# A two-layer hybrid decoder on one core: earlier first loads for the down stages, other orders in the q, k, v and gate stages, and another bank for the last level of a triangular inverse

**Trace summary.** One profiled execution on the slowest core, in us unless ns is written; L12 is line 12 of the kernel. 1 busy time (PEld: TensorE's weight loads), 2 busy tenths in 40 slices (PEclk: granted clock), 3 DMA queues, 4 the chain that ended last, 5 costly groups with the idle time before them and its releaser, 6 DMA issues. The chain is left out here.

```text
span 2830.5 us, 45339 instructions
## 1 busy us (share of the span) xinstructions
PE 2733.1 (97%) x17635; PEld 2303.7 (81%) x17635; DVE 2111.0 (75%) x3262; ACT 1288.4 (46%) x2294; POOL 344.1 (12%) x273
## 2 busy tenths in 40 slices
PE   9999988999999999999999998899999999999998
PEld 7888877888888888878878886788888888888786
DVE  6644455684799999888889884356548999998878
ACT  5333245752454444443446753566543544444332
POOL 0000075240100000000000001356511000000001
PEclk9999999999999999999999999999999999999999
DMA  4333252515322222295222423532042122223752
GB/s 181 119 112 111 82 201 74 144 55 183 123 78 92 83 87 90 75 353 171 101 83 97 164 85 113 192 103 92 18 157 107 59 90 82 90 79 133 290 188 84
DMA packets 163502, 341.21 MB, mean 121 GB/s; under 512 B 35616, under 2 KB 69600, under 8 KB 152672
## 3 DMA queue, kind: packets, MB, share of 16 engines
q1 hardware_dynamic: 144720, 323.64, 32.4%
q10 hardware_dynamic: 18576, 14.75, 1.7%
HBM read 254.27 MB, written 84.05 MB: 120 GB/s over the span
## 5 line engine op out<-in xcount | busy, mean ns | idle before, releaser
L2248 POOL TENSOR_TENSOR ffn_down_rstd<-ffn_down_rstd,ffn_down_power 128x1 f32<-128x1 f32 x15 | 14.9, 993 | 1273.4 <-DVE ffn_down_rstd L2186 1273.4
L844 DVE TENSOR_TENSOR even_in_w_lo<-even_in_raw_left,even_in_w_hi 128x512 fp32r<-128x512 f32 x80 | 49.9, 686 | 88.1 <-ACT even_in_w_hi L769 88.1
L727 PE MATMUL even_in_acc<-even_in_w_hi,even_x_hi 128*128 128x512 f32 x256 | 99.6, 389 | 0.0
L728 PE MATMUL even_in_acc<-even_in_w_lo,even_x_hi 128*128 128x512 f32 x256 | 99.6, 389 | 0.0
L729 PE MATMUL even_in_acc<-even_in_w_hi,even_x_lo 128*128 128x512 f32 x256 | 99.6, 389 | 0.0
L3736 DVE SCALAR_TENSOR_TENSOR even_mixed<-even_mixed,odd_qkv_taps 128x1023 f32<-128x1023 f32 (+2 forms) x72 | 92.1, 1281 | 4.9 <-ACT even_mixed L3570 3.2
L3219 DVE CUSTOM_DVE_ANT_0 dil_probs<-dil_bank,dil_mask 128x128 f32<-128x128 f32 (+1 forms) x192 | 56.0, 347 | 38.3 <-PE dil_bank L3129 33.4
L729 PE MATMUL even_in_acc<-even_in_w_hi,even_in_s_lo 128*128 128x512 f32 x192 | 74.7, 389 | 0.0
L727 PE MATMUL even_in_acc<-even_in_w_hi,even_in_s_hi 128*128 128x512 f32 x192 | 74.7, 389 | 0.0
L728 PE MATMUL even_in_acc<-even_in_w_lo,even_in_s_hi 128*128 128x512 f32 x192 | 74.7, 389 | 0.0
L3179 ACT ACTIVATE dil_probs<-dil_probs,dil_neg_peak 128x128 f32<-128x128 f32 (+1 forms) x192 | 70.7, 442 | 4.2 <-DVE dil_neg_peak L3224 4.1
(11 more groups left out here) (815 smaller groups left out, 9275.6 us busy)
## 6 DMA issues: line engine op xcount, KB each, us to landing
ffn_w_raw<-in_ffn_up SPq DMA_DIRECT2D x42, 1024.0 KB, 4.8
even_mixed<-in_ffn_down SPq DMA_DIRECT2D x28, 512.0 KB, 4.0
odd_mixed<-in_ffn_down SPq DMA_DIRECT2D x28, 512.0 KB, 3.8
hp<-even_in_stage SPq DMA_DIRECT2D x13, 1024.0 KB, 4.2
even_out_w_raw<-in_ev_w_out SPq DMA_DIRECT2D x22, 512.0 KB, 3.6
hidden<-even_mixed SPq DMA_DIRECT2D x22, 512.0 KB, 2.6
ffn_w_raw<-in_od_w_qkv SPq DMA_DIRECT2D x11, 1024.0 KB, 5.6
hidden<-odd_mixed SPq DMA_DIRECT2D x22, 512.0 KB, 2.6
```

Of the source, the lines that this page charges most:

```text
L727: pe.matmul(to, hi[:, tok], wh, start=(opens and k == 0), stop=False, skip_group_check=not opens)
L728: pe.matmul(to, hi[:, tok], wl, start=False, stop=False, skip_group_check=not opens)
L844: dve.tensor_tensor(w_lo[:, p % 2, k], source(i)[:, k], f32(w_hi[:, p % 2, k]), ALU.subtract).then_inc(lo_ready, 1)
```

**Starting point.**

| what | before |
|---|---|
| time, median of 3 (lowest to highest) | 2833.2 us (2829.39 to 2836.89) |
| the profiled execution's own time | 2832.31 us |
| its span in the profile | 2830.5 us |
| TensorE matmul (PE) busy | 2733.1 us, 97% |
| VectorE (DVE) busy | 2111.0 us, 75% |
| ScalarE (ACT) busy | 1288.4 us, 46% |
| GpSimd (POOL) busy | 344.1 us, 12% |
| mean granted TensorE clock | 0.994 |

**Reference program.**

```python
def _odd_mixer(x, w_in, conv_w, a_log, dt_bias, norm_w, w_out):
    hproj = x @ w_in
    qkv = jax.nn.silu(_causal_dwconv(hproj[..., :3 * GDN_W], conv_w))
    gate = hproj[..., 3 * GDN_W:4 * GDN_W]
    ...
    o = _rms(_gated_delta_rule(q, k, v, beta, g)) * norm_w.astype(F32)
    o = (_merge(o) * jax.nn.silu(gate.astype(F32))).astype(x.dtype)
    return o @ w_out

def _gated_delta_rule(q, k, v, beta, g):
    ...
    a_mat = jnp.eye(c, dtype=F32) + jnp.where(strict, jnp.einsum('bhnid,bhnjd->bhnij', kb, k) * decay, 0.0)
    rhs = jnp.concatenate([v * beta[..., None], kb * jnp.exp(gc)[..., None]], -1)
    sol = lax.linalg.triangular_solve(a_mat, rhs, left_side=True, lower=True, unit_diagonal=True)
    ...

def _conv_ffn(x, w_up, conv_w, conv_b, w_down):
    hproj = _causal_dwconv(x @ w_up, conv_w) + conv_b
    gate, val = hproj[..., :D_FF], hproj[..., D_FF:]
    return (jax.nn.silu(gate) * val) @ w_down
```

**Patch.**

- Up stages, last round: their sync queue now also issues four row loads, two more weight loads and two ring loads that the down stage used to issue after the barrier between the stages; the tiles lie in memory that is free by then. The store of the last hidden rows stands behind them in the queue.
- Down stage: the last tiles' `finish` comes one tile later on VectorE, and the split of the next stage's first weights after the second of them.
- q, k, v stage: the 22 dummy transposes (`keep_busy`) ahead of the first product are gone, the first difference and the first split come ahead of the silus on ScalarE and ahead of the second `other_taps` on VectorE, and two transposes of tiles move behind later products.
- Gate stage: VectorE reads the chunk sums out of PSUM ahead of the second low split; TensorE waits for that reading one product tile later.
- Delta rule: the last level's products go to the bank half of `e_ps` (banks 0 and 1) and no longer wait for the copy of the next tile's first `x`; that wait moves to `new_values`. On VectorE `x_blk` is joined before `xt_blk`, and `decayed_queries(n + 1, 1)` follows the last join. Half of the filler `qk(n + 1, 1)` moves behind level 5's products.

```diff
 # OpeningWeights, OpeningRows
+    def load_ring(self, sp):
+        KH = KF // 2
+        for q, k in enumerate((KH, 0)):
+            sp.dma_start(self.ring[q], self.w[:, k:k + 2, HALF:2 * HALF]).then_inc(self.ring_in[q], 16)
...
+    def load_kept(self, sp):
+        for j in range(4):
+            cut = slice(2 * j, 2 * j + 2)
+            sp.dma_start(self.kept[:, cut], self.dram[:, cut, HALF:SEQ]).then_inc(self.kept_in[j], 16)
 # ffn_up, sync
             rows.load(sp)
+            following.load_ring(sp)
+            sp.wait_ge(prod_done, ORDER * (W - 1) + 2)
+            for j in range(2):
+                following.load(sp, j)
             for s in range(2):
-                sp.wait_ge(prod_done, ORDER * (W - 1) + 2 + s)
-                following.load(sp, s)
+                sp.wait_ge(h_stored[s], 64)
+            sp.wait_ge(prod_done, ORDER * (W - 1) + 3)
+            rows.load_kept(sp)
+            sp.wait_ge(prod_done, ORDER * (W - 1) + 4)
+            for j in range(2, 4):
+                following.load(sp, j)
             store_h(sp, KF - 2)
 # project_blocks, sync
-            for j in range(2, BLOCKS):
+            for j in range(4, BLOCKS):
                 load_a_kept(j)
                 load_w_kept(j)
             for j in range(2):
-                load_a_kept(j)
                 load_a(0, j)
-                load_ring(2 * j)
-                load_ring(2 * j + 1)
-                load_w_kept(j)
+                if j > 0:
+                    load_ring(2 * j)
+                    load_ring(2 * j + 1)
 # conv_tokens, TensorE
-                if m > 0 or i > 0:
-                    pe.wait_ge(lo_done, ORDER * m + i + 1)
+                pe.wait_ge(lo_done, ORDER * m + i + 1)
...
-                if m == 0 and i == 0:
-                    keep_busy(pe, result(0, 0)[:, 0:P], ident, 22)
-                    pe.wait_ge(lo_done, 1)
 # conv_tokens, ScalarE
-            for g in range(2):
-                silu(g)
-            evict(1, 0)
             act.wait_ge(early_done, 1)
             for k in range(KH):
                 first_difference_hi(k)
-            for i in range(3):
+            silu(0)
+            split_hi(0, 0)
+            evict(1, 0)
+            for i in range(1, 3):
                 split_hi(0, i)
-            evict(1, 1)
+            take_rows(0)
             for i in range(3, ORDER):
                 split_hi(0, i)
-            take_rows(0)
+            silu(1)
+            evict(1, 1)
 # conv_tokens, VectorE
-            for g in range(2):
-                other_taps(g)
+            other_taps(0)
             for k in range(KH):
                 first_difference_lo(k)
             split_lo(0, 0)
             add_sources(0)
-            for i in range(1, ORDER):
+            for i in range(1, 3):
+                split_lo(0, i)
+            other_taps(1)
+            for i in range(3, ORDER):
                 split_lo(0, i)
 # project_gate and project_decay
+                    if p == 1 and t == 2:
+                        other.run("pe_last", pe)
...
+            other.run("dve_read", dve)
             split_lo(2)
             other.run("dve_late", dve)
+            add(0)
+            split_lo(3)
...
-            add(0)
-            split_lo(3)
...
+    def wait_read(pe):
         pe.wait_ge(d_step, 22)
 # delta_rule, TensorE
             def first_x(m):
                 pe.wait_ge(start_done, m + 1)
                 if m > 0:
                     pe.wait_ge(x_joined, JV * m)
+                    pe.wait_ge(xt_done, LV * m - 2)
...
-                if l == LEVELS and n + 1 < TT:
-                    pe.wait_ge(x_copied, 2 * (n + 1) + q + 1)
...
-                        mm = pe.matmul(d_ps[q][low, h % HG], t_m[high, h], xt_blk[high, s, h], start=True, stop=True)
+                        mm = pe.matmul(last_ps[q][low, h % HG], t_m[high, h], xt_blk[high, s, h], start=True, stop=True)
 # new_values
+                if n + 1 < TT:
+                    pe.wait_ge(x_copied, 2 * (n + 1) + q + 1)
 # order of the levels
                     if l == 5 and more:
-                        qk(n + 1, 1)
+                        qk_opens(n + 1, 1)
+                        qk_heads(n + 1, 1, slice(0, HG // 2))
                     if l == LEVELS and more:
                         first_x(n + 1)
                     for q in range(2):
                         products_x(n, l, q)
+                    if l == 5 and more:
+                        qk_heads(n + 1, 1, slice(HG // 2, HG)).then_inc(qk_done, 1)
 # delta_rule, VectorE
+                    dve.tensor_tensor(group(x_blk, q), group(x_blk, q), e_ps[q], ALU.subtract).then_inc(x_joined, 1)
                     dve.tensor_tensor(group(xt_blk[:, s], q), group(xt_blk[:, s], q), d_ps[q], ALU.subtract).then_inc(xt_done, 1)
-                    dve.tensor_tensor(group(x_blk, q), group(x_blk, q), e_ps[q], ALU.subtract).then_inc(x_joined, 1)
...
+                    for q in range(2):
+                        join(n, l, q)
                     if l == LEVELS and more:
                         decayed_queries(n + 1, 1)
-                    for q in range(2):
-                        join(n, l, q)
```

More of the change, by code:

```diff
@@ L155, in __init__, with place, load, split_hi @@
     def __init__(self, top, name, place, w):
-        self.hi, self.lo, self.raw = (part.rearrange("p (k n) -> p k n", n=HALF) for part in place)
+        self.hi, self.lo = (part.rearrange("p (k n) -> p k n", n=HALF) for part in place[:2])
         self.w = w
-        self.w_in = [top.sem(f"{name}_w_open{s}") for s in range(2)]
+        self.kept_in = [top.sem(f"{name}_w_kept_in{j}") for j in range(4)]
+        self.ring_in = [top.sem(f"{name}_w_ring_in{e}") for e in (6, 7)]
         self.w_hi_done, self.w_lo_done = top.sem(f"{name}_w_hi_done"), top.sem(f"{name}_w_lo_done")
[L161 to L167, removed]
+    def place(self, sc):
+        with ExitStack() as shared:
+            self.raw = Scope(sc.nc, shared, sc.prefix).sbuf("w_early", [P, 2, 4, HALF])
+        self.kept = self.raw.rearrange("p a k n -> p (a k) n")
+    def load(self, sp, j):
+        cut = slice(2 * j, 2 * j + 2)
+        sp.dma_start(self.raw[:, j // 2, 2 * (j % 2):2 * (j % 2) + 2], self.w[:, cut, 0:HALF]).then_inc(self.kept_in[j], 16)
+    def load_ring(self, sp):
+        KH = KF // 2
+        for q, k in enumerate((KH, 0)):
+            sp.dma_start(self.ring[q], self.w[:, k:k + 2, HALF:2 * HALF]).then_inc(self.ring_in[q], 16)
+    def split_hi(self, act, s):
+        act.wait_ge(self.kept_in[s], 16)
+        act.copy(self.hi[:, 2 * s:2 * s + 2], self.raw[:, 0, 2 * s:2 * s + 2]).then_inc(self.w_hi_done, 1)
     def split_lo(self, dve, s):
@@ L935, in ffn_up @@
         sums = x_raw[:, 6:8].rearrange("p a (k n) -> p (a k) n", n=P).rearrange("p (i k) n -> p i k n", k=KH)
+        ring = [x_raw[:, e].rearrange("p (k n) -> p k n", n=HALF) for e in (6, 7)]
         taps = kept.sbuf("taps", [P, KF, 2, FFN_CONV + 1])
         kept.sbuf("align", [P, 16])
+        following.place(sc)
         t_hi = sc.sbuf("t_hi", [P, 3, KH, HALF], F32R)
         t_lo = sc.sbuf("t_lo", [P, 3, KH, HALF], F32R)
+        following.ring = ring
         u1, u2, u3, u4 = (sc.sbuf(f"u{n}", [P, HALF]) for n in range(1, 5))
@@ L1220, in _ @@
                     rows.split_hi(act)
-                    following.split_hi(act)
+                    for s in range(2):
+                        act.wait_ge(prod_done, ORDER * m + 2 + s)
+                        following.split_hi(act, s)
                 if more:
@@ L1841, in project_blocks @@
         else:
+            sc.sbuf("align", [P, 6 * 32])
             (a_kept, own_a), (a_raw, own_w) = block_half(sc, "a_kept", "a"), block_half(sc, "a_raw", "w")
@@ L1847, in project_blocks @@
         EARLY = Late.FIRST if turning else 0
-        a_kept_in, w_kept_in, a_in = ([sc.sem(f"{part}_in{j}") for j in range(BLOCKS)] for part in ("a_kept", "w_kept", "a"))
-        w_in = [sc.sem(f"w_in{e}") for e in range(TT + 2)]
+        a_kept_in, w_kept_in = (early + [sc.sem(f"{part}_in{j}") for j in range(4, BLOCKS)]
+                                for part, early in (("a_kept", rows.kept_in), ("w_kept", first.kept_in)))
+        a_in = [sc.sem(f"a_in{j}") for j in range(BLOCKS)]
+        w_in = [first.ring_in[e - 6] if e in (6, 7) else sc.sem(f"w_in{e}") for e in range(TT + 2)]
         left_in, whole_in, right_in = sc.sem("left_in"), sc.sem("whole_in"), sc.sem("right_in")
@@ L1863, in project_blocks @@
         dram = rows.dram
+        a_blocks, w_blocks, a_others = (rows.kept, a_kept), (first.kept, w_kept), (a_raw, a_raw)
         LEFT, RIGHT = slice(0, NB), slice(NB, 2 * NB)
@@ L1875, in kept @@
         def kept(x, j):
-            return x[:, 2 * j:2 * j + size(j)]
+            early, later = x
+            return (early if j < len(rows.kept_in) else later)[:, 2 * j:2 * j + size(j)]
         def place(q):
@@ L1909, in a_source @@
             i, j = c // BLOCKS, block(c)
```

(59 more changed lines are left out.)

24 lines of the change are left out of this document (13 added, 11 removed).

**Outcome.** The edit saved 1.0% of the run time.

| what | before | after |
|---|---|---|
| time, median | 2831.97 us (2829.39 to 2836.89, 4 runs) | 2805.81 us (2803.27 to 2807.05, 4 runs) |
| the profiled execution's span | 2830.5 us | 2805.2 us |
| ratio of the times | | 0.9896, 95% interval 0.9883 to 0.991 |

The kernel became 1.0% faster, 26 us in the medians and 25.3 us in the two profiled executions. The kernel before has one more run here than ahead of the prediction.

A forecast was written before the change was run, and what follows sets the result against it. TensorE, busy 97% of the span, was taken as the bound. Savings of 8 (delta rule) + 5 (gate) + 3 (q, k, v) + 1 (down stages) = 17 us gave 2816 us, 8 times in 10 between 2808 and 2825.

The forecast's parts named there:

- Down stages: Down stages: early loads touch waits of about 1 us each, no TensorE wait is for a transfer; 1 us expected.
- The q, k, v stage: q, k, v stage: 22 dummy transposes (2.56 us) and 1.0 us of waiting behind them both go; 3 us expected.
- The gate stage: Gate stage: TensorE's 5.7 us stop for the chunk sums goes, as VectorE's reading ends some 3 us earlier; 5 us expected.
- The delta rule: Delta rule: waits for the copy of x and for x_blk total 9.2 us; 8 us of them expected to go.
- The wait for the copy of x: Delta rule, last level: 7 waits for the next tile's copy, 5.6 us in all, taken away by the new bank.
- The term for x_blk: Delta rule, last level: 8 waits, 3.6 us; swapped join brings x_blk 0.4 us earlier, half a filler covers the rest.
- The slower ending: Up stages' last hidden-row store behind eight loads delays down-stage loads; TensorE starves some 15 us in each, about 2846 us.

**Why the prediction was wrong.**

Forecast were 17 us, measured 26; 2805.81 us lies below the range of 2808 to 2825. The direction was right, and the waits that were to go in the q, k, v stage, the gate stage and the delta rule did go. The main cause of the outcome is that TensorE, 97% busy and the engine on which every stage concerned waits, lost stops and dummy work in five stages, which became 2.6 to 6.7 us shorter each. A smaller cause is its clock, for which the forecast had no term: in these stages TensorE worked 18.9 us at half clock before and 10.2 us after, worth an estimated 4.4 of the 25.3 us between the two profiles. With each part made alone the times fell by 0.32% (down), 0.21% (gate) and 0.40% (delta rule) and stayed the same within the noise with the q, k, v part (a ratio of 1.0004, 0.9992 to 1.0016), together 0.89%, beside 1.04% for the whole.

**Down stages: forecast 1 us, measured 2.6 and 5.5. This is the step that failed**, "the early loads touch waits of about 1 us each; no wait of TensorE there is for a transfer". With 7.1 us it is most of the 9 us that were missing. The sentence on TensorE is true, and the conclusion from it is not. In the second down stage VectorE, which makes the sums and low splits for TensorE, stood 5.8 us for transfers within the first 62 us, and TensorE met the late splits as four longer gaps, of 0.66, 1.41, 0.50 and 0.50 us between starts 0.23 apart, only two of which the list of waits shows. With the loads moved (and the tiles in their new places, which the same kernel has) the gaps are gone, and that brought 2.5 us in the first down stage and 2.4 in the second. Two more terms were not priced at all: the later `finish`, which scales a finished tile on VectorE, and the size of a spare tile ahead of the last operands, which stands in the full diff only. The later `finish` no longer leaves VectorE waiting 0.5 us for GpSimd's root in each of the last four tiles: from the start of the last matmul to the end it takes 12.3 us instead of 14.0, and 12.2 with only that order and a smaller spare tile. In that same kernel the stage was 1.3 us shorter ahead of the last matmul, most of it by denser matmuls, which come from the changed placement.

The end of the kernel after (timeline of VectorE) shows what the later `finish` does: another tile's `centre` fills the time in which the root is computed, and the last operations of 1.3 us follow each other without a stop.

```profile
2796.25 1.28 DVE L2230 SCALAR_TENSOR_TENSOR ffn_down_y<-ffn_down_y,ffn_down_rstd,ffn_down_affine 128x1024 f32<-128x1024 f32 x1
2797.45 1.28 DVE L2224 SCALAR_TENSOR_TENSOR ffn_down_y<-ffn_down_y,ffn_down_mean_var,ffn_down_affine 128x1024 f32<-128x1024 f32 x1
2798.77 1.29 DVE L2230 SCALAR_TENSOR_TENSOR ffn_down_y<-ffn_down_y,ffn_down_rstd,ffn_down_affine 128x1024 f32<-128x1024 f32 x1
```

Before, the last of them was preceded by a stop:

```profile
2824.09 1.28 DVE L2196 SCALAR_TENSOR_TENSOR ffn_down_y<-ffn_down_y,ffn_down_rstd,ffn_down_affine 128x1024 f32<-128x1024 f32 x1 [0.50 <-POOL ffn_down_rstd L2248]
```

**The q, k, v stage: forecast 3, measured 6.5.** The 22 dummy transposes (2.56 us) and the wait behind them (1.0) went in full, which is 3.5; with this part alone the waits for turned tiles fell by 0.7 us as well, and it brought 4.8, of which 0.6 us are not put down to a row. The other 1.6 us came from outside the stage: its first matmuls had run at a granted clock of 0.72, and with the later `finish` and the smaller spare tile in the first down stage they run at 1.00, with no change in the q, k, v stage itself (276.7 instead of 278.3 us).

**The gate stage: forecast 5, measured 6.7.** The mechanism was right, and the stop of 5.7 us went whole. VectorE's reading of the chunk sums came 1.6 us earlier after the stage's first matmul, not 3, and the later wait of TensorE covered the rest. What was not counted is the clock: TensorE ran at 0.50 for 5.3 us right after the stop, 12 matmuls 0.43 us apart instead of 0.23, worth 2.6 us. That went too, and a slow opening of the stage (0.72 over 6 us) took back 1.7 us by estimate. The gate part alone gave the same 90.1 us.

**The delta rule: forecast 8, measured 5.1; with its part alone 8.6.** That 8.6 lies near 8 is partly luck, since the clock gave a share of it. The wait for the copy of x (5.6 us) was rightly read as the larger one: with the bank changed alone the stage took 269.2 us instead of 277.0. The term for x_blk was mis-sized. The 3.6 us of waits for it on the last level went with the swapped joins and moved fillers, and these brought 0.8 us beside the bank alone (268.4 after 269.2 us): the wait for GpSimd's start of the next tile grew from 1.2 to 2.8 us and the stops with no releaser from 8.0 to 9.1. The "5.1" also leans on the profile of before: four kernels in which this stage was not touched took 279.7, 284.7, 279.2 and 280.7 us for it, all with a clock of 0.95 to 0.98, more than the 277.0 of before. Against the mean of those five, 280.3, the 271.9 after are 8.4 us less. But that difference holds much of the clock: with half the time at half clock taken off each (10.2 to 27.3 us in the five, 6.8 after), the five are at 271.1 to 272.9 us, the kernel after at 268.5, the bank alone at 267.5 and the whole delta part alone at 266.7. So by this estimate the waits themselves are worth 3.6 us in the whole change and 5.4 with the part alone, less than the 8 forecast.

**The slower ending** was priced at 2846 us, from loads that would hold up the last store of hidden rows. It did not come: with eight more loads ahead of that store, TensorE has no wait in either down stage but the 1.2 us at the barrier, where all engines leave the stage before together.

**What to carry to other kernels.**

When the bounding engine shows no wait for a transfer, look one step back: the engine that prepares its operands may be standing for one, and the delay arrives as a row of small gaps, partly below what the list of waits shows. Price every hunk of a diff, reorderings and spare tiles too. Beside each stop of TensorE read the granted clock after it, and compare stages of two profiles only after taking off what the time at half clock costs.

**What the runs showed of the hardware.**

- **The clock's price.** At the half level the 512-column matmuls start 0.43 us apart (the opening of q, k, v before), at the full one 0.227 us apart in the second down stage after (50 in 11.33 us). The Trainium skill, "TensorE: Matmul & The Clock Gate", section "Wait — 56ns, not 53.3ns?", states 426.7 and 215.7 ns; the first agrees, the second does not for these fp32r matmuls, and the measured spacing stands.
- **Which openings are slow.** The q, k, v opening ran at 0.72 in the five kernels in which TensorE's barrier stop ahead of it was 2.1 us, and at 1.00 in the three in which it was 1.7 to 1.8 us. But the gate stage's opening has a stop of 2.1 us in every kernel, and was at 1.00 in three of them (the kernel before, the delta rule's part alone and its bank alone) and at 0.72 in the other five. So the length of the last stop doesn't decide alone. The Trainium skill, "TensorE: Matmul & The Clock Gate", says in the section "What's actually happening" that the number of slow matmuls at a start changes from run to run of one kernel. No kernel here has two traces in which to count them; the mean granted clock of the kernel before did change from run to run, from 0.990 to 0.995 over 25 runs.
- **Stops inside a group.** In the delta rule TensorE also stops in the middle of a group of 16 matmuls between which the program waits for no semaphore; in the kernel after, here within the second of two such groups (timeline):

```profile
1848.18 0.92 PE L4449 MATMUL gdn_bank<-gdn_x_blk,gdn_b_across 64*64 64x64 f32 x24
1850.29 0.45 PE L4449 MATMUL gdn_bank<-gdn_x_blk,gdn_b_across 64*64 64x64 f32 x8 [1.19 <-issue]
```

  The sum of all stops with no releaser was 5.8 to 7.2 us in the five kernels with the old delta rule, 8.0 with the bank alone, 9.1 with the whole delta part alone and 10.9 after. What causes them stays open; they grew as the waits that the program asks for went.
- **Placement.** Shrinking a spare tile ahead of the last operands from 39 to 32 elements brought the starts 0.24 us apart in the second down stage from 74 of 923 (50 to 74 in five kernels) to 21, and left the first down stage as it was (24 and 22). The whole change, which no longer has the tile at that place, had 2. Which operand's address does it was not tried.
